# Later modulation products of an mLSTM block spread over the four partition quarters of a PSUM bank

## The edit

The stationary operand of a later product grows from 2 to 32 columns, of which 30 are zero. K-step k writes the quarter k % 4 of the bank's partitions, so that each quarter sums two k-steps. Whole columns of 128 partitions are copied out, and the closing step is a matmul against a 128 x 2 matrix of zeros and ones, which turns the rows and sums the four quarters. That matmul is an fp32 product where a transpose stood before. VectorE clears the stationary tile before ScalarE fills its two columns.

```diff
--- before.py
+++ after.py
@@ -79,7 +79,7 @@
 CONST = Columns([
     ("ident", P), ("ones", P), ("inv_d", P), ("inv_c", P), ("inv_v", P), ("before", P), ("slot", P),
     ("eps", 1), ("diff_eps", 1), ("part", 1),
-    ("mask_fwd", ALLT), ("mask_bwd", ALLT),
+    ("mask_fwd", ALLT), ("mask_bwd", ALLT), ("quarters", 2),
 ])
 
 
@@ -114,7 +114,7 @@
         "before": (p < j), "slot": np.broadcast_to(j, (P, P)),
         "eps": np.full((P, 1), EPS),
         "diff_eps": np.full((P, 1), DIFF_EPS), "part": p - (P - 8),
-        "mask_fwd": fwd, "mask_bwd": bwd,
+        "mask_fwd": fwd, "mask_bwd": bwd, "quarters": (p % 32 == np.arange(2)[None, :]),
     }
     const = np.concatenate([np.asarray(parts[n], f) for n in CONST.at], axis=1)
 
@@ -714,9 +714,9 @@
         hout = sb("hout", [P, TT, D_ML])
         ss, rs = sb("ss", [P, TT * H_M]), sb("rs", [P, 2, TT * H_M])
         N_LATER, HALF, M_AT, BM = 16, 256, DV, 6
-        aw, cs = [sb(f"w_ada{s}", [P, KT, HALF]) for s in range(2)], sb("silu_c", [P, KT, 2])
-        ada_row = sb("ada_rows", [2, N_LATER, HALF])
-        aw_in, aw_used, cs_done = [sem("w_ada_in0"), sem("w_ada_in1")], sem("w_ada_used"), sem("silu_c_done")
+        aw, cs = [sb(f"w_ada{s}", [P, KT, HALF]) for s in range(2)], sb("silu_c", [P, KT, 32])
+        ada_row = sb("ada_rows", [P, N_LATER, HALF])
+        aw_in, aw_used, cs_done, cs_zero = [sem("w_ada_in0"), sem("w_ada_in1")], sem("w_ada_used"), sem("silu_c_done"), sem("silu_c_zero")
         row_copied, rows_kept, parts_done = sem("row_copied"), sem("rows_kept"), sem("parts_done")
         EARLY, LATE = 4, 2
         IN_UNITS = [4, 6, 10, 12, 16, 18, 22, 24, 28, 30]
@@ -743,14 +743,15 @@
 
             @block.scalar
             def _(act):
-                act.activation(cs[:].rearrange("p k c -> p (k c)"), VEC.of(m.vec, "c"), ACT.Silu).then_inc(cs_done, 1)
+                act.wait_ge(cs_zero, 1)
+                act.activation(cs[:, :, 0:2], VEC.of(m.vec, "c").rearrange("p (k c) -> p k c", c=2), ACT.Silu).then_inc(cs_done, 1)
                 act.wait_ge(l_abs, 1)
                 act.activation(tmp[:], tmp[:], ACT.Exp, scale=-1.0).then_inc(l_exp, 1)
                 act.wait_ge(l_exp, 1)
                 act.activation(tmp[:], tmp[:], ACT.Ln, bias=1.0).then_inc(l_ln, 1)
                 def keep_row(n, bank):
                     act.wait_ge(aw_used, n + 1)
-                    act.activation(ada_row[:, n, :], ps[0:2, bank, M_AT:M_AT + HALF], ACT.Copy).then_inc(row_copied, 1)
+                    act.activation(ada_row[:, n, :], ps[:, bank, M_AT:M_AT + HALF], ACT.Copy).then_inc(row_copied, 1)
 
                 for n in range(2):
                     keep_row(n, BM + n)
@@ -800,6 +801,7 @@
             @block.vector
             def _(dve):
                 own = Steps(own_s)
+                dve.memset(cs[:], 0.0).then_inc(cs_zero, 1)
                 dve.memset(zero[:], 0.0)
                 for t in sums:
                     ins = dve.memset(t[:], 0.0)
@@ -831,7 +833,7 @@
                     dve.wait_ge(pv_done, n + 1)
                     if n in IN_UNITS:
                         j = EARLY + IN_UNITS.index(n)
-                        dve.tensor_copy(ada_row[:, j, :], ps[0:2, BM, M_AT:M_AT + HALF]).then_inc(rows_kept, 1)
+                        dve.tensor_copy(ada_row[:, j, :], ps[:, BM, M_AT:M_AT + HALF]).then_inc(rows_kept, 1)
                     to, pv = hout[:, i, h * DV:(h + 1) * DV], ps[:, 6 + n % 2, 0:DV]
                     if r == 0:
                         ins = dve.tensor_scalar(to, pv, c[:, 6, 0:1], None, ALU.mult)
@@ -902,8 +904,8 @@
                 def later_part(n, bank):
                     pe.wait_ge(aw_in[n % 2], 16 * (n // 2) + 16)
                     for k in range(KT):
-                        mm = pe.matmul(ps[0:2, bank, M_AT:M_AT + HALF], cs[:, k, :], aw[n % 2][:, k, :],
-                                       start=(k == 0), stop=(k == KT - 1))
+                        mm = pe.matmul(ps[32 * (k % 4):32 * (k % 4) + 32, bank, M_AT:M_AT + HALF], cs[:, k, :], aw[n % 2][:, k, :],
+                                       start=(k < 4), stop=(k >= KT - 4))
                     mm.then_inc(aw_used, 1)
 
                 pe.wait_ge(sel_in, 16)
@@ -985,7 +987,8 @@
                 pe.wait_ge(rows_kept, len(IN_UNITS))
                 pe.wait_ge(row_copied, EARLY + LATE)
                 for t in range(2 * N_LATER):
-                    mm = pe.transpose(ps[:, 5, 2 * t:2 * t + 2], ada_row[:, t // 2, (t % 2) * P:(t % 2 + 1) * P], ident[0:2, 0:2])
+                    mm = pe.matmul(ps[:, 5, 2 * t:2 * t + 2], ada_row[:, t // 2, (t % 2) * P:(t % 2 + 1) * P], CONST.of(m.const, "quarters"),
+                                   start=True, stop=True)
                 mm.then_inc(parts_done, 1)
 
                 for i in range(TT):
```

## What the kernel has to compute

```python
mx = [t[:, None, :] for t in jnp.split(jax.nn.silu(c) @ w_ada[l] + b_ada[l], 6, axis=-1)]
mc = [t[:, None, :] for t in jnp.split(jax.nn.silu(c_ctx) @ w_ada[l] + b_ada[l], 6, axis=-1)]
hx = _modulate(_rms_norm(x, g_pre_mix[l]), mx[0], mx[1])
hc = _modulate(_rms_norm(ctx, g_pre_mix[l]), mc[0], mc[1])
yx, yc = _token_mixer(hx, hc, ...)            # holds the mLSTM
x = x + mx[2] * _rms_norm(yx, g_post_mix[l])
hx = _modulate(_rms_norm(x, g_pre_ffn[l]), mx[3], mx[4])
x = x + mx[5] * _rms_norm(_moe_ffn(hx, ...), g_post_ffn[l])
```

## Where the time went without the edit

| what | value |
|---|---|
| time, median of 3 runs | 2772.32 us (2767.68 to 2776.68) |
| the profiled execution: its own time | 2772.39 us |
| the profiled execution: span, granted TensorE clock | 2770.6 us, 0.949 |
| TensorE matmul (PE) busy | 2509.9 us, 91% |
| TensorE weight load (PEld) busy | 1840.9 us, 66% |
| VectorE (DVE) busy | 1577.3 us, 57% |
| ScalarE (ACT) busy | 1206.5 us, 44% |
| later modulation weights, 16 loads of 1024 KB | 4.8 us median from issue to landing |
| mLSTM block | from about 235 us to 418 us of the span |

### One profiled run, no edit

The page is one execution under the profiler, slowest core; times in us unless marked ns, Lnnn a source line. Parts: engine busy times, 40 slices in busy tenths (PEclk is TensorE's granted clock), DMA queues, the critical chain, the costliest instruction groups (busy, mean ns, idle before and its releaser), DMA issues. The chain is left out here.

```text
span 2770.6 us, 31611 instructions
## 1 busy us (share of the span) xinstructions
PE 2509.9 (91%) x10934; PEld 1840.9 (66%) x10934; DVE 1577.3 (57%) x2670; ACT 1206.5 (44%) x1916; POOL 359.6 (13%) x232
## 2 busy tenths in 40 slices
PE   6988988769999999995499989999989998999997
PEld 2854557537777766673466657888866676788886
DVE  4883764257777777774733335755733344575573
ACT  4214425236666666663444433423423433343341
POOL 0540000002112221121033200000003320000000
PEclk9988998779999999998799989999999998999999
DMA  6202221329999999996422012222232201222322
GB/s 246 86 23 95 77 77 69 156 96 349 364 347 355 363 358 346 361 373 237 185 92 78 16 65 91 91 92 106 77 113 92 84 22 61 91 91 91 106 74 78
DMA packets 87015, 427.72 MB, mean 154 GB/s; under 512 B 19760, under 2 KB 19888, under 8 KB 51184
## 3 DMA queue, kind: packets, MB, share of 16 engines
q1 hardware_dynamic: 67600, 392.59, 38.8%
q0 software_dynamic: 19296, 33.60, 3.4%
HBM read 415.62 MB, written 38.80 MB: 164 GB/s over the span
## 5 line engine op out<-in xcount | busy, mean ns | idle before, releaser
L1594 DVE TENSOR_TENSOR w_gu_low<-raw,w_gu_high 128x1024 fp32r<-128x1024 f32 x264 | 322.5, 1223 | 121.5 <-ACT w_gu_high L1543 111.8
L1543 ACT ACTIVATE w_gu_high<-raw 128x1024 fp32r<-128x1024 f32 x264 | 279.8, 1061 | 109.0 <-PE banks L1499 107.6
L2488 PE MATMUL banks<-h_high,w_high 128*128 128x512 f32 x704 | 275.9, 392 | 13.3 <-DVE w_low L2588 13.3
L2488 PE MATMUL banks<-h_low,w_high 128*128 128x512 f32 x704 | 275.4, 391 | 0.0
L2488 PE MATMUL banks<-h_high,w_low 128*128 128x512 f32 x704 | 275.3, 391 | 0.0
L1511 PE MATMUL banks<-raw,act_t 128*128 128x512 f32 x528 | 237.6, 593 | 0.9 <-ACT act_t L1566 0.9
L1499 PE MATMUL banks<-w_gu_high,x_t_high 128*128 128x512 f32 x528 | 213.9, 405 | 2.0 <-DVE x_t_low L1601 2.0
L1499 PE MATMUL banks<-w_gu_high,x_t_low 128*128 128x512 f32 x528 | 208.0, 394 | 0.0
L1499 PE MATMUL banks<-w_gu_low,x_t_high 128*128 128x512 f32 x528 | 207.6, 393 | 0.0
L2515 ACT ACTIVATE w_high<-raw 128x2048 fp32r<-128x2048 f32 (+2 forms) x74 | 124.1, 1676 | 156.4 <-PE banks L2498 152.7
L1672 POOL DMA_INDIRECT x_rows<-h_rows,token_i x68 | 69.7, 1025 | 899.1 <-DVE token_i L1622 890.6
(11 more groups left out here) (403 smaller groups left out, 5087.2 us busy)
## 6 DMA issues: line engine op xcount, KB each, us to landing
raw<-in_w_e SPq DMA_DIRECT2D x198, 1024.0 KB, 9.5
raw<-in_w_up SPq DMA_DIRECT2D x42, 1024.0 KB, 4.8
w_ada<-in_w_ada_later SPq DMA_DIRECT2D x16, 1024.0 KB, 4.8
expert_rows<-y_rows SPq DMA_DIRECT2D x16, 1024.0 KB, 11.3
raw<-in_w_down SPq DMA_DIRECT2D x16, 768.0 KB, 4.2
w_qkv<-in_w_even SPq DMA_DIRECT2D x7, 1536.0 KB, 6.7
w_qkv<-in_w_odd SPq DMA_DIRECT2D x7, 1536.0 KB, 6.6
w_in<-in_w_in SPq DMA_DIRECT2D x20, 512.0 KB, 3.3
```

The source lines that it names most:

```text
L1543: act.activation(w_gu[c].high[:].rearrange("p j n -> p (j n)"), ex.chunk(c, s), ACT.Copy).then_inc(gu_high, 1)
L1594: dve.tensor_tensor(w_gu[c].low[:].rearrange("p j n -> p (j n)"), ex.chunk(c, s), w_gu[c].high[:].rearrange("p j n -> p (j n)").bitcast(F3 ...
L2488: mm = pe.matmul(ps[:, 2 * s + c, :], wp[:, at:at + P], hp[:, k, :], start=(k == 0 and i == 0), stop=(k == KT - 1 and i == 2))
```

## A guess before measuring

TensorE was taken to set the pace where the change acts (busy 94.04 of 97 us). Terms 16 + 3 + 3 - 1 - 0.3 made some 20 us, taken as 18 for waits on VectorE's chains: 2754 us, range 2741 to 2770.

## Timing with the edit

The kernel needs nearly the same time, 0.49% less.

| | before | after |
|---|---|---|
| time, median | 2772.32 us (2767.68 to 2776.68) | 2757.07 us (2756.91 to 2758.21) |
| ratio to before | | 0.9951, interval 0.9932 to 0.9969 |
| span of the profiled execution | 2770.6 us | 2755.1 us |
| granted TensorE clock, mean | 0.949 | 0.940 |
| PE busy | 2509.9 us | 2497.4 us |

What follows compares the result with a forecast made beforehand.

Steps and rivals of the forecast that it cites:

- The size of the overlap: Later parts: different quarters overlap, a product's two matmuls do not; nine steps of 226 ns, 2.03 us, saving 1.6 us a part.
- the premise behind the nine steps: Later parts: matmuls start in program order, and one finding its quarter busy holds back those behind it.
- the prediction's rival for a part: Full overlap on four quarters: 0.9 us a part, loop and selection up to 32, end at most 3; kernel 2743 us.
- 16 us forecast for the loop: Ten parts in the loop, 1.6 us saved on each, give 16 us, as VectorE has room.
- 3 us for the two parts among the selection products: The two later parts standing among the selection products, shortened by overlapping quarters, save 3 us.
- The clock was forecast at 1 us: First two parts: no gain, as VectorE's run sums end at 249.4 anyway; the clock may warm up later, about 1 us lost.
- The closing of the block: 3 us forecast: Closing two parts take 7.07 us and hold back the square root at 406.33, past sums ending at 403.0; about 3 us saved.
- in the shadow of VectorE's normalization: Closing of the block: the final matmuls double to 64, but run hidden behind VectorE's normalization.
- The clearing of the wider stationary operand: Ahead of VectorE's run sums: clearing the wider stationary tile costs 0.3 us.
- The strongest way to the other side: Quarters do not overlap and narrow-to-full switches cost a few tenths on 16 parts, or the granted clock falls; 2778 us.
- Its second half: Alternative route to 2778 us: the granted clock falls because TensorE idles more.

## Looking back

### Why the prediction was right on the time and wrong in its terms

The prediction was 2754 us for a measured 2757.07, in a range of 2741 to 2770. The sum is close because two terms were missed in opposite directions: the overlap of the quarters gave more than forecast, and the low clock behind the first two parts cost more. That they nearly cancel is luck.

**The main cause.** Matmuls on different quarters of the partitions overlap. A part of 16 matmuls fell from 3.62 to 1.07 us in the sub-units, with the single matmul's recorded duration at 379 ns in both. With all k-steps put back on one quarter, and the wider operand and the new closing step kept, a part took 3.64 us and the kernel 2771.05 us, a ratio of 1.0000 to the kernel before. TensorE set the pace of the sub-units, so almost all of the ten parts' saving came through: 10 x 2.55 = 25.5 us of shorter parts, and 22.0 us of a shorter stretch. Of the other 3.5 us, 2.9 went to the clock, since the first scores products took 7.16 us for 4.72 and the next 2.54 for 2.10.

**The size of the overlap was too small.** The step that failed: the two matmuls of one product share a quarter and would not overlap, so a part would be nine steps of 226 ns, 2.03 us. It was 1.07 us. Matmuls on the same quarter do follow one another: sixteen on one quarter took 3.64 us. What fell is the premise behind the nine steps, that a matmul waiting for its quarter holds back those behind it. With neighbouring k-steps on one quarter, four matmuls in a row, a part took 1.09 us and the kernel 2757.16 us; by the premise it would have been 2.9 us. Four matmuls on each of four quarters, with no holding back, give 4 x 226 ns, 0.9 us, which was the prediction's rival for a part and lies closer to the 1.07 us. The premise goes with the program order of starts that the Trainium skill ("TensorE: Matmul & The Clock Gate", Part 3) states. Whatever that order is, it cost no such waiting here, and the measurement decides. That separate column tiles run side by side, as the same part and "TensorEngine Tiling (Array Packing)" (Tiling Modes) say, agrees with 1.07 us for 3.62. The terms: 16 us forecast for the loop and 22.0 measured; 3 us for the two parts among the selection products, where 2 x 2.55 = 5.1 us come out at the full clock. The rival with this full overlap came to 2743 us for the kernel; with all parts but the first two on four quarters, so that the clock was kept, the kernel took 2739.92 us.

**The clock was forecast at 1 us and cost about 14 to 17.** The prediction said that a later warm-up of the first two parts may lose about 1 us, and let the loss end there. In fact the selection products behind them ran wholly at the low clock. Before, the first two parts kept TensorE at work for 8.43 us up to the first selection product, and the clock rose on the way. After, they took 1.94 and 1.93 us and left 2.24 us idle, and the clock did not rise. The selection stretch then ran at a granted clock of 0.50, though TensorE was busy for 26.12 of 26.60 us. It took 26.54 us, where the changed kernel with its first two parts back on one quarter took 14.18: 12.4 us. The sub-units lost 1.15 us more against that kernel, which makes 13.5 us.

The kernel with the two parts put back took 2739.92 us, 17 us below the change as made. About 2 us of the 17 lie ahead of the selection products, which started at 248.07 us of its span for 250.06. Three other kernels timed together with it also started them at 247.8 to 248.3, so these 2 us are no effect of the edit. One of the three, the changed kernel with neighbouring k-steps on one quarter, took 2757.16 us all the same. Its clock rose in the second part, fell again in 4.06 us of idle time, and came back only at about 294.9 us of the span, for 289.2 in the change as made. Against it the two long parts save 12.4 us in the selection stretch and 4.3 us in the sub-units, some 17 us together.

Ten unused products that kept TensorE busy across the gap, with all parts on four quarters, gave 2745.90 us, and the same 14.18 us stretch in the fastest execution, of 2741.27 us; why the median lies 6 us above the kernel with two long parts is open. Six, which ended 1.48 us early, gave 2755.78 us, and a stretch of 24.3 us in the execution of 2757.38 us. So it is the clock, and the lost work of TensorE ahead of the selection products is what loses it: the clock did not rise there, or it rose and fell again in the idle time or soon after it.

**The closing of the block: 3 us forecast, 1.7 measured.** The square root moved up as forecast, by 3.3 us against VectorE's sums. But the 64 closing matmuls were put in the shadow of VectorE's normalization, and they did not fit. They took 11.86 us, about 185 ns each, where the 32 transposes had taken 2.10 us. The transposes of the outputs started 1.7 us after VectorE's last tile, for 0.15 us before. With all parts on one quarter and the new closing step kept, they started 2.65 us after it, and the closing took 24.49 us for 21.94 before, so the closing step makes this delay without the quarters. The clock has a share in it: the first 17 closing matmuls took 1.9 us at a granted clock of 1.00, about 0.11 us each, and the others, at 0.51, about 0.21 us each. At the first pace all 64 would take some 7.2 us and end before VectorE's last tile; this is an estimate from the pace of the first 17, and no run tried it.

**The clearing of the wider stationary operand** was forecast at 0.3 us ahead of VectorE's run sums. It took 0.27 us, and the run sums ended at 250.01 for 249.43. The first selection product started at 250.06 for 250.10. In the kernel before it was the first two parts that held it, 0.7 us past the run sums, so shorter parts were worth up to 0.7 us there, where the prediction put nothing. The later run sums used this up.

**The strongest way to the other side**, no overlap and dearer switches between narrow and full products, did not occur: the value product starts 1.00 us after the beginning of a part of 1.07 us, so no extra time for a switch is to be seen. Its second half, that the granted clock falls as TensorE idles more, did occur. It cost 14 to 17 us, about half of the 32 us that the change gains when the first two parts stay long and the clock is kept (2739.92 us for 2772.02 before, on the same chip).

Why the clock stayed low through 26 us of nearly full TensorE activity stays open. Nor did a clock that was up stay up for good: it fell early in the sub-units in the kernel before (at about 271.8 us) and in the kernel with two long parts (at about 263.3 us), and it did not fall there with all parts on one quarter. The Trainium skill ("TensorE: Matmul & The Clock Gate", Part 1) says that the clock gate follows how busy TensorE has been. The fall of the clock in the 4.06 us of idle time with neighbouring k-steps on one quarter agrees with that. For the selection products the rows do not settle it: TensorE was recorded busy for 26.12 of 26.60 us at a granted clock of 0.50, and for 13.67 of 14.20 us, in the same products, at 1.00.

### What to carry to other kernels

Products with few stationary columns and several k-steps can be spread over the four quarters of a bank and summed later: a part fell from 3.62 to 1.07 us, and to 1.09 us with the quarters taken in the other order that was tried. When work on TensorE is shortened ahead of a wait, look at the granted clock of the next stretch. Here the first two parts, which held up the next stage by 0.7 us at most, carried the clock for the stage behind them. Leaving them long gave a kernel 17 us faster than shortening them, of which 14 to 17 us are the clock. Price the step that sums the quarters as well: 64 small fp32 matmuls with 128 stationary columns took 11.86 us, most of it at the low clock, and outlasted the work that was to hide them.

### What the runs showed of the hardware

- Sixteen matmuls of 256 moving columns on four quarters take 1.07 us, on one quarter 3.64 us, with 32 stationary columns in both. Four in a row on the same quarter cost no more than four in turn (1.09 us).
- The granted clock can stay at 0.50 with TensorE recorded busy for 26.12 of 26.60 us, and at 1.00 through the same instructions when it was up as they began and no gap stood before them (13.67 of 14.20 us busy). With a gap of 1.48 us ahead of them it fell some 2 us after they began, in one profiled execution.
- The clock rose from 0.50 to 1.00 during the second of two parts of 1.9 and 1.7 us in one kernel, and was lost again in the 4.06 us of idle time that followed; in another kernel with parts of the same work it did not rise before the selection products or in them.
- Small fp32 matmuls of 128 stationary and 2 moving columns took about 0.11 us each at a granted clock of 1.00 and about 0.21 us each at 0.51.
- Times followed the clock: with the gap filled only in part, three executions of one kernel took 2754.19 to 2757.56 us at a mean granted clock of 0.941 to 0.942, and one took 2742.40 us at 0.947.
